# A two-layer decoder trunk on eight cores: pool sums one row later, two operations moved from VectorE to ScalarE

### What does this kernel compute?

```python
# layer 0 (even)                                     # layer 1 (odd)
x = x + 0.5 * swiglu(rmsnorm(x, g[0]), ...)          # the same half FFN
h = rmsnorm(x, g[1])
q, k, v, gate_b, gate_c, hc = split(h @ mix_w_in)    # mix = pool_mixer(h): mean over the last 2, 4, 8 or 16
att  = swa_prompt(rope(q), rope(k), v, sink)         #   rows minus h, a 256 x 256 linear map per group, times a scale
conv = causal_dwconv(gate_c * hc, conv_w)            # 3 taps: out = w0*u[t-2] + w1*u[t-1] + w2*u[t]
x = x + concat([att, gate_b * conv]) @ mix_w_out     # x = x + mix
x = x + 0.5 * swiglu(rmsnorm(x, g[2]), ...)          # the same half FFN
# rmsnorm(x, g) = x * rsqrt(mean(x*x) + eps) * g;  one more rmsnorm at the end
# swa_prompt: softmax over a band of 128 keys back, in blocks of 128 queries, with a sink logit in the denominator
```

### Which lines change?

Three edits. The pool stage keeps the newest row's squares back (`flush(1)` for `flush()`), so that a row's sums are emitted one row later. The copy of the transposed P from PSUM to SBUF (`pt_copy`, 128 x 1024) moves from VectorE to ScalarE. The first of the convolution's three taps, a multiplication by a per-partition scalar, moves from VectorE's `conv` to a new function of ScalarE, `conv_tap`, with a semaphore of its own, `cv0`; the remaining two taps stay on VectorE.

```diff
 class ScalarE(Engine):
+    def pt_copy(self, g, i_, u):
+        M, S = self.M, self.S
+        self.wait_ge(S.tp, (g.i, i_))
+        if i_ >= 2:
+            self.wait_ge(S.pv, (g.i, i_ - 2))
+        self.e.copy(out=M.pTf[:, i_ % 2], in_=M.bankb[u.i]).then_inc(S.pt.h, S.pt.tick((g.i, i_)))
+
+    def conv_tap(self, g, i_, s, ms, r1):
+
+        M, S = self.M, self.S
+        self.wait_rel(r1)
+        self.wait_ge(S.u, (g.i, i_, s.idx))
+        if g.i == 1:
+            self.wait_ge(S.car, "uT")
+        for (c0, c1, typ) in parts(g, ms):
+            src = M.uT[:, i_, c0:c1] if typ == 'p' else M.usx[:, i_, 0:64]
+            self.e.activation(out=M.rp[:, r1.i, c0 - ms.c0:c1 - ms.c0], in_=src, func=AF.Copy, scale=M.cs(C_CONVW + i_)).then_inc(
+                S.cv0.h, S.cv0.tick((g.i, i_, s.idx)))
...
 class VectorE(Engine):
     def conv(self, g, i_, s, ms, r1):
         M, S = self.M, self.S
-        self.wait_rel(r1)
-        self.wait_ge(S.u, (g.i, i_, s.idx))
-        if g.i == 1:
-            self.wait_ge(S.car, "uT")
+        self.wait_ge(S.cv0, (g.i, i_, s.idx))
         for (c0, c1, typ) in parts(g, ms):
...
-            self.e.tensor_scalar(out=cvt, in0=us[0], scalar1=M.cs(C_CONVW + i_), scalar2=None, op0=ALU.mult).then_inc(
-                S.cv.h, S.cv.tick((g.i, i_, s.idx, typ, 0)))
             for d in (1, 2):
-                self.wait_ge(S.cv, (g.i, i_, s.idx, typ, d - 1))
+                if d == 2:
+                    self.wait_ge(S.cv, (g.i, i_, s.idx, typ, 1))
                 self.e.scalar_tensor_tensor(out=cvt, in0=us[d], ...
...
-    def pt_copy(self, g, i_, u):
-        M, S = self.M, self.S
-        self.wait_ge(S.tp, (g.i, i_))
-        if i_ >= 2:
-            self.wait_ge(S.pv, (g.i, i_ - 2))
-        self.e.tensor_copy(out=M.pTf[:, i_ % 2], in_=M.bankb[u.i]).then_inc(S.pt.h, S.pt.tick((g.i, i_)))
...
 # mixer, chb_unit, e2
                 U.u_mult(g, i_, s, st["h"], r0)
                 st["h"].rel = r0.rel = S.u, (g.i, i_, s.idx)
+                U.conv_tap(g, i_, s, ms, r1)
                 U.conv(g, i_, s, ms, r1)
...
 # pool_stage
             for m in range(KC):
                 z(si, m)
-                nxt.flush()
+                nxt.flush(1)
                 squares()
```

More of the change, by code:

```diff
@@ L301 @@
     project = rope_cos = rope_sin = k_out = v_rows = v_copy = vs_rows = vs_copy = nothing
-    c_copy = u_mult = conv = gconv = carry_u = carries = conv_store = out_row = out_add = nothing
+    c_copy = u_mult = conv_tap = conv = gconv = carry_u = carries = conv_store = out_row = out_add = nothing
     scores = maxes = exps = den = scaled = transposes = pt_copy = pv = att_copy = nothing
@@ L1875, in __init__ @@
         self.pm, self.z = sem("pool_means"), sem("pool_z")
+        self.pt, self.cv0 = sem("pT"), sem("conv_tap")
         self.silu, self.sq, self.ln, self.r, self.pre = (sem(n) for n in ("silu", "squares", "ln", "rms", "preload"))
@@ L1883, in __init__ @@
         self.rpm, self.rope, self.u, self.cv, self.gcv = (sem(n) for n in ("rope_terms", "roped", "u", "conv", "gated_conv"))
-        self.mx, self.negm, self.den, self.pnd, self.pt = (sem(n) for n in ("max", "neg_max", "den", "p_dve", "pT"))
+        self.mx, self.negm, self.den, self.pnd = (sem(n) for n in ("max", "neg_max", "den", "p_dve"))
         self.car, self.ss, self.souc, self.sptd, self.cset = (sem(n) for n in ("carried", "s_softmax", "s_out", "s_pT_dve", "constants"))
```

### What did one profiled run look like?

The page is one execution under the profiler, slowest core; times in us unless marked ns, Lnnn a source line. Parts: engine busy times, 40 slices in busy tenths (PEclk is TensorE's granted clock), DMA queues, the critical chain, the costliest instruction groups (busy, mean ns, idle before and its releaser), DMA issues.

```text
span 2414.3 us, 42425 instructions; the slowest of 8 cores (2411.5 to 2414.3 us)
## 1 busy us (share of the span) xinstructions
PE 2324.4 (96%) x15519; PEld 1478.1 (61%) x15536; DVE 899.7 (37%) x1810; ACT 628.2 (26%) x1448; POOL 291.0 (12%) x513
## 2 busy tenths in 40 slices
PE   6999999999999997999999999989999999979998
PEld 3555655666666665666656665556666666656665
DVE  3222587522242226222432238762223322362224
ACT  4111154311121114212231114432111211151111
POOL 1001143000100000001000013400000001030000
PEclk9999999999999998999999999999999999989999
DMA  7538432444444442434564534354443544334442
GB/s 166 82 60 139 62 44 42 72 78 75 75 70 80 72 78 45 97 67 77 106 150 68 91 58 72 55 71 71 70 70 54 97 68 72 54 62 80 68 73 75
DMA packets 68408, 184.96 MB, mean 77 GB/s; under 512 B 9616, under 2 KB 18256, under 8 KB 67920
## 3 DMA queue, kind: packets, MB, share of 16 engines
q0 software_dynamic: 53568, 157.34, 40.5%
q1 hardware_dynamic: 14640, 24.90, 3.5%
HBM read 329.58 MB, written 11.99 MB: 141 GB/s over the span
## 4 chain that ended last, share of the span: by engine, by line
PE 85%; DVE 8%; issue 3%; ACT 2%; DMA 1%; DVEq 0%; ACTq 0%; SPq 0%; POOL 0%; POOLq 0%
PE ps_gupair L311 68%; PE ps_bk L311 17%; DVE sb_hT L708 2%; DVE sb_st L807 1%; DVE sb_rp L775 1%; DMA sb_wring<-wgu 1%; DVE sb_xs L882 1%; DMA sb_xs<-xin 0%; DVE sb_reg L833 0%; DVE sb_xs L716 0%; DVEq L281 0%; DVE sb_ovl L757 0%; DVE sb_xs L682 0%; ACT sb_sqr L533 0%; DVE sb_rp L771 0%
## 5 line engine op out<-in xcount | busy, mean ns | idle before, releaser
L311 PE MATMUL ps_gupair<-sb_hT,sb_wring 128*128 128x384 bf16 (+4 forms) x8688 | 1338.9, 317 | 8.7 <-DVE sb_hT L708 4.8
L311 PEld LDWEIGHTS ps_gupair<-sb_hT,sb_wring 128*128 128x128 bf16 x8688 | 852.6, 98 | 490.3 <-issue 21.8
L675 DVE TENSOR_TENSOR sb_ovl<-sb_rp,ps_gupair 128x384 bf16<-128x384 f32 (+4 forms) x528 | 279.2, 529 | 971.6 <-PE ps_gupair L311 967.2
L526 ACT ACTIVATE sb_rp<-ps_gupair 128x384 f32<-128x384 f32 (+4 forms) x528 | 248.2, 470 | 994.3 <-PE ps_gupair L311 994.0
L311 PE MATMUL ps_bk<-sb_ovl,sb_wring 128*128 128x384 bf16 (+4 forms) x2312 | 374.5, 315 | 2.0 <-DVE sb_xs L876 2.0
L311 PE MATMUL ps_gupair<-sb_ovl,sb_wring 128*128 128x384 bf16 (+4 forms) x2312 | 374.4, 315 | 1.1 <-DVE sb_xs L876 0.5
L311 PEld LDWEIGHTS ps_bk<-sb_ovl,sb_wring 128*128 128x128 bf16 x2312 | 226.1, 98 | 127.5 <-issue 3.2
L311 PEld LDWEIGHTS ps_gupair<-sb_ovl,sb_wring 128*128 128x128 bf16 x2312 | 226.1, 98 | 126.3 <-issue 1.7
L910 POOL DMA_DIRECT2D sb_wring<-wgu x176 | 93.6, 533 | 1208.8 <-PE ps_gupair L311 1068.3
L545 ACT ACTIVATE sb_rp<-sb_xs 128x384 f32<-128x384 f32 (+4 forms) x168 | 84.2, 501 | 430.5 <-DVE sb_xs L682 430.3
L708 DVE SCALAR_TENSOR_TENSOR sb_hT<-sb_xs,sb_cst,ps_bk 128x384 bf16<-128x384 f32 (+4 forms) x280 | 148.7, 584 | 28.7 <-ACT ps_bk L555 28.5
(11 more groups left out here) (122 smaller groups left out, 824.3 us busy)
## 6 DMA issues: line engine op xcount, KB each, us to landing
sb_wring<-wgu POOLq DMA_DIRECT2D x176, 512.0 KB, 5.9
sb_wring<-wd POOLq DMA_DIRECT2D x128, 352.0 KB, 5.4
sb_wring<-wmi POOLq DMA_DIRECT2D x46, 256.0 KB, 5.6
sb_wring<-wmo POOLq DMA_DIRECT2D x16, 256.0 KB, 4.5
sb_xs<-xin SPq DMA_DIRECT2D x4, 768.0 KB, 17.7
y_main<-sb_xs SPq DMA_DIRECT2D x8, 384.0 KB, 2.5
sb_xs<-xin SPq DMA_DIRECT2D x4, 400.0 KB, 7.7
sb_xs<-xin SPq DMA_DIRECT2D x1, 1536.0 KB, 6.3
```

Source lines behind the costliest of these rows:

```text
L311: return self.e.matmul(out, lhsT=lhsT, rhs=rhs, start=start, stop=stop)
L526: self.e.activation(out=M.rp[:, sl.i, 0:n], in_=M.bank[ug.i][:, 0:n], func=AF.Silu).then_inc(S.silu.h, S.silu.tick((g.i, f, j, s.idx)))
L675: self.e.tensor_tensor(out=M.aT[:, j, s.c0:s.c1], in0=M.rp[:, sl.i, 0:n], in1=M.bank[uu.i][:, 0:n], op=ALU.mult).then_inc(S.a.h, S.a.tick( ...
```

### How fast was the old version?

| | |
|---|---|
| time, median of 3 runs | 2416.09 us (2416.08 to 2416.6) |
| the profiled execution's own time | 2415.87 us |
| its span, slowest core | 2414.3 us |
| TensorE matmuls busy | 2324.4 us (96%) |
| VectorE busy | 899.7 us (37%) |
| ScalarE busy | 628.2 us (26%) |
| GpSimd busy | 291.0 us (12%) |
| first group: mixer, pool stage | about 307 to 460 us, 925 to 966 us |
| second group: mixer, pool stage | about 1490 to 1640 us, 2118 to 2160 us |

### What happened to the run time?

The kernel needs nearly the same time, 0.31% less.

The changed kernel takes 2409.41 us, against 2416.35 us before, timed beside it: 6.9 us between the medians. The ratio is 0.9969, 95% interval [0.9957, 0.998], which is 7.5 us, and the profiled spans differ by 7.7 us in the mean of the cores. One of the six executions of the changed kernel took 2821.49 us, with the cores of one die at a granted clock of 0.82; such slow executions, which several of the kernels here have now and then, are left out of the medians and ratios. The profiled execution took 2408.08 us with a span of 2406.5 us.

The account below looks back on a forecast made before the run. TensorE was taken to bound the kernel nearly everywhere, except in the pool and the mixer. Pool 5 us plus mixer 5 us made 10 us, from 2416 to 2406 us; predicted 2406.5 us, range 2399 to 2413.5.

Parts of the forecast that it names:

- The pool term: Both pool stages: one row of slack removes about a fifth of TensorE's 24.3 us of waits for squares, 5 us.
- The mixer term: Mixer: copy and first tap leave VectorE, 1.12 us a step; 0.15 us gained in each of 34 attention steps, 5 us.
- The tap itself gains little: Mixer convolution: first tap takes 0.43 us a step off VectorE, but the second tap now waits for ScalarE and two signals.
- The strongest way to the slower side: Mixer: waiting tap and slower copy delay ScalarE's next exponentials, 0.4 us in 34 steps, 14 us; 2425 us; chance of slower 0.06.
- The copy's gain: Mixer: moving the transposed P's copy takes 0.69 us a step off VectorE; taken as the source of the mixer's 5 us.

### Why was the prediction right, and which of its terms were not?

**The main cause.** The gain is the pool edit: keeping the newest row's squares back by one row. Alone it gave the same ratio as the full change, 0.9969 [0.9957, 0.9981]; the operations moved to ScalarE gave 0.9998 [0.9987, 1.001] alone. Before, the matmul that sums a row's squares stood in TensorE's queue right behind the next row's matmuls and waited there for an addition on VectorE and a square on ScalarE, 24.3 us in the two stages; now it waits 5.2 us.

**The pool term** (a fifth of those waits, 5 us for both stages, since where VectorE is full the wait only moves to its additions) had the mechanism right and the size too small. The edit alone took off 7.4 us by the lengths of the stages, 7.5 by the ratio. Between the first and the last addition of the stages it gave 5.2 us (4.6 in the full change), which is the forecast, and part of the wait did move: TensorE now waits 9.2 us for VectorE's additions in the two stages. VectorE is full in parts of the stage only, 23.8 us busy of 28.0 in the whole first stage.

**What the pool term left out** lies behind the pool stages, 2.2 us in the edit alone and 3.0 us in the full change. The sums matmul also stood ahead of the next FFN: before, the FFN's first matmul started 0.9 us after the start of the stage's last addition, held by a square; now it starts 0.4 to 0.5 us before it. That is 1.3 us a stage, 2.6 us in all. The low clock, 0.50 in 954 to 960 us before, is not the cause: from its first matmul on, the FFN's first 20 products took 48.5 us before and after in the first stage, and 51.7 and 51.4 us in the second. That the clock could be used is a finding apart: with the band matmuls of the last 8 rows issued three times the same products took 47.1 us in the first stage, on the six cores that did not fall to a clock of 0.81 behind it. The page "TensorE: Matmul & The Clock Gate" of the Trainium skill, section "What's actually happening", has a half-rate clock as the state of an idle TensorE that activity releases. The trace agrees in direction: 0.50 stands where TensorE was thin, though not idle (3.16 us busy of 6), and 1.00 returned behind it, under the FFN's matmuls.

**The mixer term** (0.15 us in each of 34 attention steps, 5 us) is the one that failed: it measured 0.4 us, -0.7 us in the first mixer and +0.35 us in the second. Two steps of it were wrong.

- "The tap itself gains little" was too kind: it costs. The tap alone on ScalarE made the mixers 1.5 and 1.9 us longer, the copy alone made them 1.6 and 0.8 us shorter. In the convolution the product, the taps and the last product follow one another; sending the first tap to ScalarE and waiting for it leaves VectorE idle for 0.81 us where the tap had taken 0.43 us. The strongest way to the slower side (ScalarE in order, the tap delaying the exponentials) is visible too: with the tap alone they start 1.39 us after the start of the scaling before them instead of 0.48 us. The tap cost 3.4 us alone where 14 us were named for this way. With the copy moved as well it cost 2.0 us (the mixers 2.4 us shorter with the copy, 0.4 us with both); why less is not shown.
- The copy's gain was set at 5 us, spread evenly over the attention steps, and measured 2.4 us. In the first mixer there was no more to have: the copy alone brought it to 160.5 us, and leaving out two taps of the convolution on top of both moves, 160.5 us too, which fits TensorE's own pace. The second mixer's slow stretch lies behind the attention steps, in the sample attention and the last convolution units, where there is no transposed P to move. There the convolution's chain holds TensorE: leaving out the second and third tap took 6.4 us off the second mixer.

The copy itself is slower on ScalarE, 1.01 us against 0.69, and still gains: ScalarE had room (16.41 us busy of 30 before), and no operation of VectorE waits for the copy. For both moved operations the page "ScalarE: Activation LUTs" of the Trainium skill, section "What ACT_TABLE_LOAD costs", gives 186 ns plus 0.833 ns an element, and 93 ns for each per-partition operand; an estimate by it is 1.04 us for the copy and 0.60 us for the tap, and the trace's 1.01 and 0.61 us agree.

The forecast of 2406.5 us and the measured 2409.41 us differ by little because a mixer term 4.6 us too large and a pool term 2.4 us too small partly cancel. The mechanism of the pool was right; the total was partly luck.

### What carries over to other kernels?

An engine that reduces what two other engines have just made should take the item before last: one row of slack in the emission order turned 24.3 us of waits into 5.2 us for one changed word, and part of the wait, 9.2 us, came back as waits for VectorE's additions. Look also at what stands last in the queue of a stage: a matmul held there held the whole next stage, 1.3 us each time. When moving work off a busy engine, move what the engine does not wait for (the copy), not a link in the middle of its own chain (the tap): the round trip cost 0.81 us where the work was 0.43 us. And before a gain is put down to the clock, compare the pace of the same matmuls before and after.

### What did the runs show of the hardware?

Filling the thin last rows of the pool stage with superfluous matmuls raised the granted clock there (0.64 and 0.51 became 1.00 and 0.72), and three of that kernel's ten runs took 2407 us, where the change without filling took 2409.4 us. But four took 2433 to 2435 us, and in the profiled one cores 2 and 3 ran at a granted clock of 0.81 for at least 130 us behind the stage, while cores 0 and 1 of the same die passed it at full speed (490.7 and 490.4 us for the stretch, against 518.4 us). The profiled executions of the other kernels show no such stretch. Filling is no safe gain here, and what set it off was not tried.
